# Hybrid retention and mixture-of-experts layer: retention output in channel layout from values centred per head, with the group variance by a matmul

**Profiler page.** One profiled execution on the slowest core, in us unless ns is written; L12 is line 12 of the kernel. 1 busy time (PEld: TensorE's weight loads), 2 busy tenths in 40 slices (PEclk: granted clock), 3 DMA queues, 4 the chain that ended last, 5 costly groups with the idle time before them and its releaser, 6 DMA issues.

```text
span 675.3 us, 6553 instructions
## 1 busy us (share of the span) xinstructions
PE 521.1 (77%) x2683; PEld 263.9 (39%) x2683; DVE 198.2 (29%) x332; ACT 62.3 (9%) x130; POOL 12.9 (2%) x56
## 2 busy tenths in 40 slices
PE   2899999999997995794676769567775965776484
PEld 0454788558454461261152116114311611431121
DVE  1055647784856322011101202111120202112012
ACT  3131010120131110010000001000000100001002
POOL 3020000000001000000000000000000000000000
PEclk9779999996998999698779669877966987896887
DMA  9999894885479499999999999999999999999991
GB/s 306 389 304 386 317 346 160 312 309 234 182 308 381 167 425 421 409 423 424 421 421 422 423 417 423 423 423 421 423 422 418 424 422 423 421 422 423 422 397 76
DMA packets 53840, 247.93 MB, mean 367 GB/s; under 512 B 5667, under 2 KB 5691, under 8 KB 29758
## 3 DMA queue, kind: packets, MB, share of 16 engines
q1 hardware_dynamic: 53822, 247.68, 91.7%
HBM read 246.63 MB, written 1.05 MB: 367 GB/s over the span
## 4 chain that ended last, share of the span: by engine, by line
PE 55%; DMA 38%; DVE 2%; SPq 2%; issue 1%; ACT 1%; DVEq 0%; ACTq 0%
DMA ring<-in_expert_w_up 34%; PE ps L754 11%; PE ps L741 9%; PE ps L555 9%; PE ps L568 6%; PE ps L655 4%; PE ps L781 4%; PE ps L747 3%; DMA ring<-in_ada_w 3%; PE ps L545 2%; DMA arena<-in_expert_w_down 2%; PE ps L530 1%; SPq L440 1%; DVE arena L1383 1%; PE ps L706 1%
## 5 line engine op out<-in xcount | busy, mean ns | idle before, releaser
L754 PE MATMUL ps<-ring,arena 128*32 128x512 f32 x768 | 154.9, 783 | 84.2 <-issue 55.1
L754 PEld LDWEIGHTS ps<-ring,arena 128*32 128x32 f32 x768 | 42.2, 138 | 192.8 <-issue 192.7
L781 PE MATMUL ps<-late_gate,arena 128*32 128x512 f32 x480 | 70.0, 736 | 39.1 <-DMA late_gate<-in_expert_w_down 31.0
L754 PE MATMUL ps<-arena 128*32 128x512 f32 x256 | 70.5, 706 | 0.0
L741 PEld LDWEIGHTS ps<-arena,xn 128*128 128x128 f32 x256 | 61.6, 335 | 6.6 <-issue 6.1
L741 PE MATMUL ps<-arena,xn 128*128 128x128 f32 x256 | 63.1, 409 | 0.4 <-DVE arena L1323 0.4
L555 PE MATMUL ps<-ring,late_gate 128*128 128x512 f32 x128 | 58.3, 612 | 1.7 <-ACT late_gate L921 1.7
L781 PEld LDWEIGHTS ps<-late_gate,arena 128*32 128x32 f32 x480 | 19.5, 131 | 84.0 <-issue 82.4
L568 PE MATMUL ps<-late_gate,ring 128*128 128x256 f32 x192 | 41.9, 379 | 0.0
L1379 DVE TENSOR_TENSOR arena<-ps,gate_ffn 128x1024 f32<-128x1024 f32 x7 | 8.6, 1225 | 102.7 <-PE ps L781 102.7
L1366 DVE TENSOR_SCALAR arena<-arena 128x512 f32<-128x512 f32 x8 | 3.4, 427 | 119.7 <-ACT arena L1002 119.7
(11 more groups left out here) (222 smaller groups left out, 338.0 us busy)
## 6 DMA issues: line engine op xcount, KB each, us to landing
ring<-in_expert_w_up SPq DMA_DIRECT2D x32, 2048.0 KB, 32.4
late_gate<-in_expert_w_down SPq DMA_DIRECT2D x30, 2048.0 KB, 14.5
ring<-in_expert_w_gate SPq DMA_DIRECT2D x16, 2048.0 KB, 17.5
arena<-in_expert_w_gate SPq DMA_DIRECT2D x16, 2048.0 KB, 21.9
ring<-in_ada_w SPq DMA_DIRECT2D x12, 2048.0 KB, 12.2
ring<-in_w_in SPq DMA_DIRECT2D x7, 2048.0 KB, 11.6
ring<-in_w_out SPq DMA_DIRECT2D x2, 2048.0 KB, 9.7
ring<-in_expert_w_down SPq DMA_DIRECT2D x4, 512.0 KB, 16.2
```

The source lines that it names most:

```text
L754: last = mm(dst[SLOTS * k:SLOTS * (k + 1), :], xgT[:, j, SLOTS * k:SLOTS * (k + 1)], w[2 * h + k // 2][:, k % 2, jj, :], start=(j == 0), s ...
L781: last = mm(ps_xy[SLOTS * k:SLOTS * (k + 1), n * 512:(n + 1) * 512], hidT[:, j, SLOTS * k:SLOTS * (k + 1)], w(k), start=(j == 0), stop=(j ...
```

**Timings so far.**

| what | value |
|---|---|
| measured, median of 3 | 673.89 us (671.95 to 676.18) |
| profiled execution, its own time / its span | 677.04 us / 675.3 us |
| PE, DVE, ACT busy in the span | 521.1, 198.2, 62.3 us |
| DMA | 247.93 MB, mean 367 GB/s |
| chain that ended last | PE 55%, DMA 38%, DVE 2% |
| chain, products of scores and values (L592 to L594) | 157.77 to 168.01 us |
| chain, output projection (L655) | 12.20 + 17.17 us |
| chain, one set by channels (L568) / one half set by tokens (L555) | 13.81 us / 7.06 us |
| a scalar_tensor_tensor of 512 columns on DVE (L1070), mean | 752 ns |

**Computes.**

```python
def group_norm_heads(y):
    mu = jnp.mean(yf, axis=-1, keepdims=True)
    var = jnp.mean(jnp.square(yf - mu), axis=-1, keepdims=True)
    return (yf - mu) * lax.rsqrt(var + GN_EPS)
...
    proj = h @ w_in                      # h: 256 tokens x 1024, seven sets of 512 columns
    q, k, v, g, b_gate, c_gate, h_conv = jnp.split(proj, ...)
    scores = (q k^T) * decay             # 8 heads of 64 channels
    y_ret = scores v                     # causal by chunks of 64
    y_ret = silu(g) * group_norm_heads(y_ret) * beta_ret
    u = c_gate * h_conv
    y_conv = rms_norm per group of 64 (b_gate * (conv(u) + conv_b)) * beta_conv
    x = x + gate_m * (concatenate([y_ret, y_conv]) @ w_out)
...
    h = rms_norm(x, norm_ffn_g) * (1 + scale_f) + shift_f
    x = x + gate_f * hier_moe(h)         # 32 experts of 1024 x 512 (gate, up) and 512 x 1024 (down)
    return rms_norm(x, norm_final_g)
```

**Modification.** The values are centred per head as they leave PSUM (the mean over a head's channels is linear in the values, so the result of each head has mean zero). Their product with the weighted scores is made with the channels on the output partitions. The variance comes from the squares by a matmul with the block matrix that the convolution's norm uses. g is projected by channels, in four blocks, after v; its sigmoid and the root share one reciprocal. The turn of the result and its copies go.

```diff
--- before.py
+++ after.py
@@ -63,7 +63,7 @@
 
     units = [("ada", u) for u in range(4)]
     column_sets = ("q", "k", "v", "g", "b", "c", "h")
-    used = ("q", "k", "h", "c", "b", "g", "v")
+    used = ("q", "k", "h", "c", "b", "v", "g")
     for i, name in enumerate(used):
         units += [("win", column_sets.index(name))] + ([("ada", 4 + i)] if i < 6 else [])
     win_turn = {name: i + 1 for i, name in enumerate(used)}
...
@@ -142,8 +141,7 @@
 
         decay = front([H, S])
         kT = front([CT4, S])
-        g_raw = front([TT, RW])
-        tmp_c, tmp_s = g_raw[:, 0], g_raw[:, 1]
+        tmp_c, tmp_s = front([RW]), front([RW])
         assert taken[0] == KD * F
 
         b_sb = front([CT4, S])
@@ -160,6 +158,7 @@
         q_rot = front([TT, RW])
         k_rot = front([TT, RW])
         g_silu = front([TT, RW])
+        y_ret, y_root, g_work = (ap.rearrange("p t (m s) -> p (t m) s", s=S) for ap in (q_rot, k_rot, g_silu))
         scored = front([3, S + P])
         weighted = [x_flat[:, h * (S + P):(h + 1) * (S + P)] for h in range(5)] + [scored[:, h] for h in range(3)]
         cvec = sb("cvec", [P, 4, KD])
...
@@ -336,7 +332,7 @@
 
         def yT(k):
 
-            return yT_ret_half[:, k, :] if k < CT4 else qT[:, k - CT4, :]
+            return y_ret[:, k, :] if k < CT4 else qT[:, k - CT4, :]
 
         def unit_used(n):
 
@@ -404,11 +400,10 @@
             sp.wait_ge(*unit_used(NU - RING))
             load_first_gate(0)
             sp.wait_ge(weighted_ready, H)
-            sp.wait_ge(g_ready, 1)
             load_first_gate(1)
             sp.wait_ge(*unit_used(NU - RING + 1))
             load_first_gate(2)
-            sp.wait_ge(pv_done, H)
+            sp.wait_ge(pv_done, 1)
             sp.wait_ge(yT_conv, 1)
             load_first_gate(3)
             for u, k in enumerate((4, 2, 5, 3)):
@@ -561,12 +556,16 @@
                             between()
                 last.then_inc(win_done, 1)
 
+            def channel_block(name, dst, m):
+                w = unit(("win", column_sets.index(name)))
+                for j in range(KD):
+                    last = mm(dst[:, m * S:(m + 1) * S], w[:, j, m * P:(m + 1) * P], hT[:, j, :],
+                              start=(j == 0), stop=(j == KD - 1))
+                return last
+
             def win_channels(name, dst):
-                w = unit(("win", column_sets.index(name)))
                 for m in range(CT4):
-                    for j in range(KD):
-                        last = mm(dst[:, m * S:(m + 1) * S], w[:, j, m * P:(m + 1) * P], hT[:, j, :],
-                                  start=(j == 0), stop=(j == KD - 1))
+                    last = channel_block(name, dst, m)
                 last.then_inc(win_done, 1)
 
             def turn(src, done):
@@ -585,22 +584,22 @@
                 mm(dst[:, S:S + P], kT[lo:lo + 64, h // 2, P:S], qT[lo:lo + 64, h // 2, P:S],
                    start=True, stop=True).then_inc(scores_done, 1)
 
-            def apply_v(h):
-                w = weighted[h]
-                y0 = ps_q[:, h * DH:(h + 1) * DH]
-                y1 = ps_q[:, RW + h * DH:RW + (h + 1) * DH]
-                mm(y0, w[:, 0:P], v_sb[:, 0, h * DH:(h + 1) * DH], start=True, stop=True)
-                mm(y1, w[:, P:S], v_sb[:, 0, h * DH:(h + 1) * DH], start=True, stop=False)
-                mm(y1, w[:, S:S + P], v_sb[:, 1, h * DH:(h + 1) * DH], start=False, stop=True).then_inc(pv_done, 1)
-
-            def conv_means():
-
-                pe.wait_ge(convsq_ready, 1)
-                pe.wait_ge(weighted_ready, H)
+            def apply_v(m):
+                for h in (2 * m, 2 * m + 1):
+                    lo = 64 * (h % 2)
+                    mm(ps_q[lo:lo + 64, m * S:(m + 1) * S], v_sb[:, 0, h * DH:(h + 1) * DH], weighted[h][:, 0:S],
+                       start=True, stop=False)
+                for h in (2 * m, 2 * m + 1):
+                    lo = 64 * (h % 2)
+                    last = mm(ps_q[lo:lo + 64, m * S + P:(m + 1) * S], v_sb[:, 1, h * DH:(h + 1) * DH],
+                              weighted[h][:, S:S + P], start=False, stop=True)
+                return last
+
+            def group_means(src, done):
                 for i in range(2):
                     last = mm(ps_s[:, i * 512:(i + 1) * 512], conv_groups[:, :],
-                              b_sb[:, 2 * i:2 * i + 2, :].rearrange("p m s -> p (m s)"), start=True, stop=True)
-                last.then_inc(convms_done, 1)
+                              src[:, 2 * i:2 * i + 2, :].rearrange("p m s -> p (m s)"), start=True, stop=True)
+                last.then_inc(done, 1)
 
             ada(0)
             for u in range(1, 4):
@@ -633,19 +632,28 @@
             scores(0)
             scores(1)
             pe.wait_ge(u_ready, 1)
-            win_tokens("g", ps_q, between=lambda: (scores(2), scores(3)))
+            win_tokens("v", ps_q, between=lambda: (scores(2), scores(3)))
             scores(4)
             scores(5)
-            fold_unit(8)
+            pe.wait_ge(b_ready, 1)
+            channel_block("g", ps_p, 0)
             scores(6)
             scores(7)
-            pe.wait_ge(b_ready, 1)
-            win_tokens("v", ps_p, between=conv_means)
+            channel_block("g", ps_p, 1).then_inc(g_first, 1)
+            fold_unit(8)
+            pe.wait_ge(convsq_ready, 1)
+            pe.wait_ge(weighted_ready, H)
+            group_means(b_sb, convms_done)
+            pe.wait_ge(v_ready, 2)
+            for m in range(CT4):
+                last = apply_v(m)
+            last.then_inc(pv_done, 1)
+            channel_block("g", ps_p, 2)
+            pe.wait_ge(ysq_ready, 1)
+            pe.wait_ge(convroot_ready, 1)
+            group_means(y_root, gnvar_done)
+            channel_block("g", ps_p, 3).then_inc(win_done, 1)
             fold_unit(9)
-            pe.wait_ge(g_read, 1)
-            pe.wait_ge(v_ready, 2)
-            for h in range(H):
-                apply_v(h)
 
             wo = [unit(("wout", 0)), unit(("wout", 1))]
             pe.wait_ge(yT_conv, 1)
@@ -665,19 +673,13 @@
                         last = project(n, t, k)
                     last.then_inc(wout_done, 1)
 
+            pe.wait_ge(gnroot_ready, 1)
             project_conv(0, 0)
             project_conv(0, 1)
-            pe.wait_ge(centered, 1)
+            pe.wait_ge(y_copied, 1)
             project_conv(1, 0)
-            pe.wait_ge(yret_ready, 1)
-            pe.wait_ge(fold_read, 10)
-            for m in range(CT4):
-                for t in range(TT):
-                    last = nc.tensor.transpose(ps_yT[:, m * S + t * P:m * S + (t + 1) * P],
-                                               q_rot[:, t, m * P:(m + 1) * P], ident[:, :])
-            last.then_inc(yretT_done, 1)
             project_conv(1, 1)
-            pe.wait_ge(yT_ret, CT4)
+            pe.wait_ge(yret_ready, 2)
             project_ret(0)
             project_ret(1)
 
@@ -951,24 +953,18 @@
             nc.scalar.copy(b_sb, channels(ps_p)).then_inc(b_ready, 1)
             act.wait_ge(convy_ready, 1)
             nc.scalar.activation(b_sb, conv_y[:, :, :], ACT.Square).then_inc(convsq_ready, 1)
-            act.wait_ge(win_done, win_turn["g"])
-            nc.scalar.activation(g_silu, tokens(ps_q), ACT.Exp, scale=-1.0).then_inc(g_exp, 1)
-            nc.scalar.copy(g_raw, tokens(ps_q)).then_inc(g_read, 1)
-            act.wait_ge(v_first, 1)
-            nc.scalar.copy(v_sb[:, 0], ps_p[:, 0:RW]).then_inc(v_ready, 1)
+            act.wait_ge(g_first, 1)
+            nc.scalar.activation(g_work[:, 0:2, :], channels(ps_p)[:, 0:2, :], ACT.Exp, scale=-1.0).then_inc(g_exp, 1)
             act.wait_ge(convms_done, 1)
             nc.scalar.activation(b_sb, channels(ps_s), ACT.Sqrt, bias=eps_col[:, 0:1]).then_inc(convroot_ready, 1)
-            act.wait_ge(win_done, win_turn["v"])
-            nc.scalar.copy(v_sb[:, 1], ps_p[:, RW:2 * RW]).then_inc(v_ready, 1)
-            act.wait_ge(centered, 1)
-            nc.scalar.activation(k_rot, q_rot, ACT.Square).then_inc(centered_sq, 1)
-            act.wait_ge(gnvar_ready, 1)
-            nc.scalar.activation(groups[:, 2, :], groups[:, 1, :], ACT.Sqrt, bias=eps_col[:, 1:2],
-                                 scale=1.0 / DH).then_inc(gnroot_ready, 1)
-            act.wait_ge(yretT_done, 1)
-            for m in range(CT4):
-                nc.scalar.activation(yT(m), ps_yT[:, m * S:(m + 1) * S], ACT.Copy,
-                                     scale=small_cols[:, m:m + 1]).then_inc(yT_ret, 1)
+            act.wait_ge(pv_done, 1)
+            nc.scalar.copy(y_ret, channels(ps_q)).then_inc(y_copied, 1)
+            act.wait_ge(y_copied, 1)
+            nc.scalar.activation(y_root, y_ret, ACT.Square).then_inc(ysq_ready, 1)
+            act.wait_ge(gnvar_done, 1)
+            nc.scalar.activation(y_root, channels(ps_s), ACT.Sqrt, bias=eps_col[:, 1:2]).then_inc(gnroot_ready, 1)
+            act.wait_ge(win_done, win_turn["g"])
```

(69 more changed lines are left out.)

**Estimate beforehand.** TensorE was taken to bound the kernel up to the second quad of experts; 10.2 + 0.9 - 2.6 - 1.7 + 0.3 = 7.1 us saved, up to 8.6 with the clock, 4.6 without overlap, gave 666.5 us, range 663.5 to 671.5.

**Effect.** The kernel needs nearly the same time, 0.45% less.

| | before | after |
|---|---|---|
| measured, median of 22 runs | 675.41 us (671.95 to 679.68) | 672.70 us (668.52 to 675.70) |
| ratio, 95% interval | | 0.9955, 0.9937 to 0.9973 |
| profiled execution, its own time / its span | 677.04 / 675.3 us | 669.00 / 667.3 us |
| PE, DVE, ACT busy | 521.1, 198.2, 62.3 us | 512.5, 198.1, 63.2 us |

What follows compares the result with a forecast made beforehand.

Steps and rivals of the forecast that it cites:

- TensorE bounds the stage, and the transfers of the second quad follow it one for one: Up to the second quad of experts: TensorE time saved ahead of its transfers, released at 228.08 us, comes off almost whole.
- Products of scores and values from 10.2 to 2.6 us, by overlap of the two halves of the output partitions; turn of the result gone; a second group mean for 1.7 us: On TensorE's chain: 10.2 us and a 0.87 us turn removed; 2.6 us (5.1 without overlap) and a 1.72 us mean added.
- The g projection by channels is 0.3 us shorter: On TensorE: projecting g by channels was counted as a saving of 0.3 us.
- Why the old ones cost 10.2 us: The 24 old products of scores and values on TensorE, counted at 0.42 us each, 10.2 us together, all removed.
- The clock might stay up through the projection: Clock stood at 0.50 from 160 to 170 us before; if wide streams keep it up, another 1.5 us comes back.
- The convolution half of the projection covers VectorE's tail of 10.6 us: VectorE's tail after the variance, some 10.6 us from near 162 us, is covered by 13.8 us of output projection.
- Gate loads start later, but idle DMA takes that up: Gate loads start up to 11 us later, behind the scores; idle DMA before 228 us takes that up.

**Why the prediction was wrong.**

The forecast was 666.5 us, 7.4 us below the 673.89 us then known, with a range of 663.5 to 671.5; measured were 672.70 against 675.41 us, 3.0 us faster by the ratio (1.8 to 4.3 us).

**The main cause.** TensorE's path was shortened about as forecast, but the last residual add, from which the way to the experts goes on, then had to wait for VectorE and ScalarE, whose path was not shortened with it; and a spell of lower clock took more. TensorE finished the output projection 77.55 us behind the first score before, and 70.01 us after: 7.5 us saved. The last add ended at 79.16 us before and at 74.63 us after: 4.5 us saved, 3.0 less. The first gather for the experts came at 95.77 us before and at 92.92 us after: 2.85 us saved, as the granted clock fell to 0.78 and 0.88 on that way, for another 1.7 us.

The 3.0 us arise so. VectorE's two ada sums behind the gating ended 67.2 us behind the first score before and 66.0 us after, 1.3 us earlier where TensorE was 7.5 us earlier. Before, the sums ended 0.2 us ahead of the first finished product, so nothing showed; after, all residual adds stood behind them. The last add then waited for a row norm, that for a root, and the root for a table load of 1.28 us that the change had put there: its last Exp of g comes behind the last Sqrt of the group variance. The last add ended 4.62 us behind TensorE's last product, where it was 1.61 us before.

In a second profile with the same TensorE order, where only an ada sum on VectorE stood elsewhere, the lower clock fell into the projection instead. TensorE was through at 71.57 us, and the last add still ended at 74.63 us, so that loss was hidden behind the wait; the stage was 91.24 us, 4.5 us less than before. With one of the sums and the table load moved into idle time, the last add ended 1.62 us behind TensorE again, at 73.56 us, the stage was 90.79 us, and the kernel took 0.9899 of the time before (0.9856 to 0.9942), 6.8 us less, near the size that had been forecast. So the traces show the wait and its removal. Its price is less sure. By these profiles it is 3.0 us against a TensorE at full clock, 1.1 us (74.63 against 73.56) against one with the lower clock in the projection.

**Step by step.**

- *TensorE bounds the stage, and the transfers of the second quad follow it one for one*: held. Those transfers went out 5.3 us earlier, of which 2.9 us are the shorter stage and 2.4 us its earlier start. Moving a fold of the ada sums (16 one-column products) in the old kernel took 3.9 us from the stage and 4.3 us (0.9937, 0.9915 to 0.9958) from the time.
- *Products of scores and values from 10.2 to 2.6 us, by overlap of the two halves of the output partitions; turn of the result gone; a second group mean for 1.7 us*: held, with 2.75 us for the products and 1.72 us for the mean. The Trainium skill, "TensorEngine Tiling (Array Packing)", section "When to Use Tiling", names two column tiles for a stationary side of 64 columns. The trace agrees: a product of 256 columns of the c projection took 13.81 / 32 = 0.43 us, so eight of 256 and eight of 128 columns one after another would have taken 5.2 us, and they took 2.75.
- *The g projection by channels is 0.3 us shorter*: missed. Its four blocks, with other work between them, took 3.65, 3.65, 3.65 and 3.45 us, 14.4 us together, where the two halves by tokens had taken 14.1 us and the forecast had 13.8. These 0.6 us are about half of why TensorE saved 7.5 us with the clock full through the projection, where the forecast had up to 8.6, and 6.0 us without that, where it had 7.1.
- *Why the old ones cost 10.2 us*: the forecast took the row as it stood. It was mostly the clock. The same 24 products took 5.54 us at full clock once the fold of 16 one-column products no longer stood ahead of them. So about 4.7 us of the forecast saving were lost clock, which one moved line of the old kernel also recovers. At full clock the new form saves 5.5 - 2.75 = 2.8 us, plus 0.9 us for the turn, less 1.7 us for the second group mean, 2.0 us in all.
- *The clock might stay up through the projection*: half right. It stayed full there in the changed kernel's profile and then fell to 0.78 and 0.88 from 190 to 200 us, around TensorE's 2.87 us wait for the last add, which made the way from that add to the first gather 18.29 us instead of 16.61. In the second profile it fell at the start of the projection (0.66 from 165 to 170 us), TensorE waited 1.43 us for the last add with the clock at 1.00, and the way was 16.61 us. Each time the lower clock cost TensorE about 1.7 us. In two further variants (a one-element root behind the last Exp alone; the row norm behind the last add) it fell in the first group mean as well, and TensorE was through only at 73.22 us, 4.3 us earlier than before the change. The two levels are 1.2 and 2.4 GHz, as the Trainium skill has it in "TensorE: Matmul & The Clock Gate", Part 1; a product of the old kernel at 0.43 and 0.22 us agrees.
- *The convolution half of the projection covers VectorE's tail of 10.6 us*: true as far as it went. The tail took 11.3 us, the gated result was ready at 172.1 us, and TensorE wanted it at 174.3 us. The failed step is that the tail was followed only so far. Behind it stand 11.9 us of ada sums ahead of the residual adds. They were in the timeline of the kernel before, with 0.2 us of slack.
- *ScalarE*: it had no term in the sum, and that failed too. With the order Sqrt, Exp, Sqrt the trace shows a table load ahead of the Exp and one ahead of the Sqrt behind it. The latter took 1.28 us on the chain. The Trainium skill, "ScalarE: Activation LUTs", section "What ACT_TABLE_LOAD costs", states 1283 ns for it, and the trace agrees. The section adds a drain of about 1380 ns. This trace shows none: the load began 0.02 us behind the instruction ahead of it, and the root 0.01 us behind the load.
- *Gate loads start later, but idle DMA takes that up*: held. With the first gate load issued 10.7 us sooner relative to the stage the ratio was 0.9946 (0.9915 to 0.9978), the same as without within the intervals.
- *The level of before*: the range was hung on 673.89 us, a median of three; over 22 runs it is 675.41 us. That alone moved the forecast down by 1.5 us. Counted from 675.41 us the same range would have ended at 673.0 us, just above the 672.70 measured, but by luck of its width: the saving was still put at 7.4 us where 3.0 were measured.

**What stays open.** How the loss in time divides between the sums, the table load and the clock. Moved alone, the sum gave 0.9919 and the table load 0.9916, with intervals of some 0.0035 to either side, which reach that of the change. The kernel with both moves took 6.8 us less than the one before (3.9 to 9.7), but its stage was only 5.0 us shorter; its early sum also lets the first transfer of up weights start 17 us sooner relative to the stage, and what that is worth was not measured apart. With the row norm put behind the last add, the profile showed the distance of 1.62 us, and the ratio was yet 0.9942 (0.9921 to 0.9962). The timed runs show a gain over the changed kernel clearly for none of the single moves, and that of both together by an interval which just overlaps the changed kernel's. That the fold brings the clock down is supported by one pair of kernels, and it is not the whole rule: the same fold at 118 and at 137 us of the kernel before left the clock at 1.00, and the one ahead of the convolution's means in the changed kernel was followed by full clock in four profiles and by 0.74 to 0.75 in two. Moving the fold away from the start of the projection in the changed kernel was not tried.

**What to carry to other kernels.**

When a change shortens the bounding engine, follow every other engine's queue past the point where its result is consumed, and ask how much slack its next work had: an engine that finished 0.2 us ahead of need, as here, becomes the bound at once. Before counting the time of a row as work to be saved, read the granted clock beside it; if it is at half, see first whether a reorder brings it back, as it did here for 4.7 of 10.2 us. A new exponential behind the last root of a stage puts a table load on the next root, which a one-element root in idle time takes off the path.

**What the runs showed of the hardware beyond expectation.**

The same 24 f32 products of 128x128 by 64 columns took 10.2 us with 16 one-column products (2.0 us) right ahead of them, and 5.54 us without; the clock read 0.50 in the first case from 160 to 170 us and 1.00 in the second from 160 to 165 us. In the changed kernel and its variants the same fold stands right ahead of the projection. In its own profile the first 32 pieces of the projection took 14.0 us; in those of all five variants they took 15.7 us, with windows of lower clock. Two of the variants lost 1.3 to 1.6 us more at the means for the convolution (3.32 and 3.59 us, 1.98 in the other four). So in profiles of programs that TensorE runs in the same order, the time to the end of the projection differs by up to 3.2 us by where the clock falls, as much as the change was worth. Ahead of the falls at those means and in the projection TensorE was idle for at most 0.33 us; ahead of the one behind the projection it was idle for 2.87 us.
